# Expert products of a mixture layer with the weights stationary and token blocks of 160

## Chip, cores and metric

The kernel runs on one core of one Trainium2 chip. The metric is the device time of one execution in microseconds (us). Before the change it is 2639.73 us, the median of 3 runs (2639.56 to 2641.23).

## What is computed

One decoder layer over 2048 tokens of width 1024, all in float32: a layer norm, an input projection, a short convolution, a causal stick-breaking attention (8 heads of 64), an output projection with a layer norm, and a mixture of 32 experts of width 512 with two experts for each token. The change is in the mixture. Of the reference, its heart is:

```python
def expert_block(args):
    xblk, e = args
    a = jnp.matmul(xblk, w_gate[e])       # tokens x 1024 by 1024 x 512
    u = jnp.matmul(xblk, w_up[e])         # tokens x 1024 by 1024 x 512
    return jnp.matmul(jax.nn.silu(a) * u, w_down[e])   # tokens x 512 by 512 x 1024
```

The 2 x 2048 choices are sorted by expert and each expert's share is padded up to whole blocks. The results go to `y_dram` by slot, and the last stage gathers two rows of it for each token and adds them with their weights.

The routing of the reference, computed on the reference's own inputs, gives the 32 experts these numbers of tokens, in order: 109 136 116 133 121 138 102 129 134 148 137 117 145 108 110 149 119 111 103 101 142 124 121 99 147 117 125 129 148 153 183 142. In blocks of 128 that makes 16 experts of one block and 16 of two, 48 blocks. In blocks of 160 it makes 31 experts of one block and one of two (the one with 183 tokens), 33 blocks.

## The kernel before

The stages follow one another with a barrier between them: `norm_input`, `project`, `attend`, `mix`, `route`, `experts`, `combine`. In each, every engine has its own program, and semaphores order them.

Precision is kept by splitting: a float32 matrix is cast to float32r (`hi`, by ScalarE), the remainder is `lo` (a subtraction, by VectorE or GpSimd), and a product is the sum of three matmuls, hi x hi, hi x lo and lo x hi.

`route` (line 1043) finds for each token its experts and positions on VectorE, one dependent operation after another. With one-hot matrices `row_hot` (lines 1233) and `block_hot` (1235, 1237) TensorE makes the table `slots` (matmuls at 1134, copy at 1241): column b holds the tokens of block b.

`experts` (line 1244) walks the blocks with `in_order`: for each expert its blocks but the last without, and the last with, the preparation of the next expert's weights (`following`). For one block, a "slot":

- TensorE (`slot` in the last program of `experts`): the gate product, `product(gate_ps, tok_tr, gate, ...)`, then the up product in two halves of 256 columns, with the transposed tokens stationary and the weights moving; transposes of the first half of `hidden` (line 1482), of the next block's tokens (line 1454), and of the second half of `hidden`; then the down product with `hid_tr` stationary into two banks. All three products are line 1462.
- ScalarE: silu (1385), the cast of the next gate weights (1372), casts of the transposed hidden (1390) and tokens (1376), the cast of the next up weights, the copy of the result (1396), the cast of the next down weights, and the result's DMA to `y_dram` (1401).
- VectorE: `low(gate, following, 0)` (1411) stands ahead of the product of silu and up (1433); then the low halves of hidden (1437) and tokens (1416), and the rest of the gate and up splits.
- GpSimd: the gather of the block after next (1336, 1339) once the next block's tokens are turned, then the low half of the down weights in two pieces (1346).
- SyncE: loads gate, up and down weights of the next expert, each 2 MB, each once both halves of the preceding expert's are split (1323). At the end it writes zeros to the blocks of `y_dram` that no expert used (1328).

The core of the product is this:

```python
for k in range(h * pieces // 2, (h + 1) * pieces // 2):
    for a, b in ((0, hi), (0, lo), (1, hi)):
        mm = pe.matmul(out, stationary[a][:, k, :], b[w][:, k, cols], ...)
```

The second operand of `pe.matmul` is the stationary one, the third moves. Each call becomes a weight load (LDWEIGHTS) and a MATMUL.

Of the kernel before, what the change touches and what calls it, by code (L numbers as in the profile page):

```python
# [22 lines left out]
F32 = mybir.dt.float32  # L23
# [6 lines left out]
P = 128  # L30
# [14 lines left out]
SLOT_BLOCKS = (SEQ * TOP_K + EXPERTS * P) // P  # L45
SLOTS = SLOT_BLOCKS * P
# [462 lines left out]
def attend(nc, const, w_raw, w_landed, w_out, qk_dram, v_dram, mixed_dram):  # L509
# [32 lines left out]
    with ExitStack() as ctx:  # L542
# [14 lines left out]
        head_out = [m_.sb(f"a_head_out{i}", [HEAD_DIM, BANK]) for i in range(2)]  # L557
        z_ps = [m_.ps(f"a_z_ps{i}", [P, 2, BANK]) for i in range(Z)]
# [16 lines left out]
        out_sent = [m_.sem(f"a_out_sent{i}") for i in range(2)]  # L575

        with nc.Block() as block:

            @block.sync
            def _(sp):  # L580
# [14 lines left out]
                for head in range(HEADS):  # L595
                    for group in range(TG):
                        g = TG * head + group
                        row = D_CONV + head * HEAD_DIM
                        sp.wait_ge(out_ready, g + 1)
                        sp.dma_start(mixed_dram[row:row + HEAD_DIM, group * BANK:(group + 1) * BANK],  # L600
                                     head_out[g % 2][:]).then_inc(out_sent[g % 2], 16)
                    if head + 2 < HEADS:
                        stage_in(head + 2)
                for b in range(2):
                    sp.wait_ge(out_sent[b], 16 * (TG * HEADS // 2))

            @block.gpsimd
# [435 lines left out]
def route(nc, logits, weight, position_id, first_block, more_blocks, idle_blocks, slots, raw, raw_landed, router_b,  # L1043
# [7 lines left out]
    with ExitStack() as ctx:  # L1051
# [28 lines left out]
        row_of, block_of = m.sb("r_row_of", [P, TILES]), m.sb("r_block_of", [P, TILES])  # L1080
        token = m.sb("r_token", [P, TILES])
        count_i, count = m.sb("r_count_i", [P, P], I32), m.sb("r_count", [P, P])
        row_hot = [m.sb(f"r_row_hot{k}", [P, TILES, P]) for k in range(TOP_K)]
        block_hot = [m.sb(f"r_block_hot{k}", [P, TILES, SLOT_BLOCKS]) for k in range(TOP_K)]
# [12 lines left out]
        with nc.Block() as block:  # L1097

            @block.sync
            def _(sp):  # L1100
                load_row(sp, bias[:], router_b, bias_landed)
                for w in range(3):
                    sp.dma_start(raw[w][:], first_weights[w].rearrange("(k p) n -> p k n", p=P)
                                 ).then_inc(raw_landed[w], 16)
# [6 lines left out]
            def _(pool):  # L1111
                pool.iota(falling_i[:], [[-1, GROUPS]], base=GROUPS, channel_multiplier=0).then_inc(pool_const, 1)
                pool.iota(steps_i[:], [[P, TILES]], base=0, channel_multiplier=0).then_inc(pool_const, 1)
# [8 lines left out]
                pool.memset(slots[:, SLOT_BLOCKS:], 0).then_inc(pool_const, 1)  # L1122

            @block.tensor
            def _(pe):
# [5 lines left out]
                for k in range(TOP_K):  # L1131
                    pe.wait_ge(hot_ready, k + 1)
                    for t in range(TILES):
                        mm = pe.matmul(slot_ps[:, 0:SLOT_BLOCKS], row_hot[k][:, t, :], block_hot[k][:, t, :],
# [4 lines left out]
            def _(dve):  # L1139
# [66 lines left out]
                for t in range(TILES):  # L1206
# [8 lines left out]
                step(dve.tensor_scalar(idle_blocks[:], ends[0:1, EXPERTS - 1:EXPERTS], -1.0, float(SLOT_BLOCKS),  # L1215
                                       ALU.mult, ALU.add))
# [3 lines left out]
                step(dve.tensor_scalar(ends[:], ends[:], float(P), None, ALU.mult))  # L1220
                step(dve.tensor_tensor(rank[:], rank_ps[:], before[:, 0:TILES, :], ALU.add))
                step(dve.tensor_tensor(rank[:], rank[:], ends[:].unsqueeze(1).to_broadcast(by_expert), ALU.add))
                for k in range(TOP_K):
# [9 lines left out]
                    step(dve.tensor_tensor(row_hot[k][:], count[:].unsqueeze(1).to_broadcast(rows),  # L1233
                                           row_of[:].unsqueeze(2).to_broadcast(rows), ALU.is_equal))
                    step(dve.tensor_tensor(block_hot[k][:], count[:, 0:SLOT_BLOCKS].unsqueeze(1).to_broadcast(blocks),
                                           block_of[:].unsqueeze(2).to_broadcast(blocks), ALU.is_equal))
                    step(dve.tensor_tensor(block_hot[k][:], block_hot[k][:],
                                           token[:].unsqueeze(2).to_broadcast(blocks), ALU.mult))
                    dve.sem_inc(hot_ready, 1)
                dve.wait_ge(slots_summed, 1)  # L1240
                step(dve.tensor_copy(slots[:, 0:SLOT_BLOCKS], slot_ps[:, 0:SLOT_BLOCKS]))


def experts(nc, const, raw, raw_landed, first_block, more_blocks, idle_blocks, slots, w_gate, w_up, w_down, h1_dram,
# [5 lines left out]

    ident = const["ident"]
    half_cols = D_EXPERT // 2
    with ExitStack() as ctx:
# [3 lines left out]
        block_slots = m.sb("e_block_slots", [P, 1], I32)  # L1261
        tokens = m.sb("e_tokens", [P, D])
        tok_tr = [m.sb(f"e_tok_tr{i}", [P, KC, P], F32R) for i in range(2)]
        gated = m.sb("e_gated", [P, D_EXPERT])
        hidden = m.sb("e_hidden", [P, D_EXPERT])
        hid_tr = [m.sb(f"e_hid_tr{i}", [P, FC, P], F32R) for i in range(2)]
        result, zero = m.sb("e_result", [P, D]), m.sb("e_zero", [P, D])
        tok_ps = m.ps("e_tok_ps", [P, KC, P])
        gate_ps = m.ps("e_gate_ps", [P, D_EXPERT])

        half_ps = [m.ps(f"e_half_ps{i}", [P, 2, half_cols]) for i in range(2)]
# [417 lines left out]
```

## Time and profile before

| | |
|---|---|
| median of 3 runs | 2639.73 us |
| the profiled execution | 2644.83 us, span 2643.3 us |
| TensorE busy | 2207.0 us (83% of the span) |
| VectorE, ScalarE, GpSimd busy | 1387.3, 1232.6, 889.9 us |
| granted TensorE clock, mean | 0.924 |
| first gate matmul to end of the last down matmul | 1530.15 to about 2496.15 us: 966 us |

Stages, by their first and last rows: norm and projection to 645 us, attention 645 to 1200, output projection and norm to 1452, routing to 1520, experts 1520 to 2501, combination to the end. "Busy" of TensorE counts a matmul until its modelled end, and matmuls overlap, so its rate is read from the distance between starts and not from the mean duration.

### The profile page before, as it was taken

The page shows a single profiled execution, that of the slowest core. Times are in us where ns is not written, and L with a number is a line of the kernel's source. Part 1 is how long each engine was busy: PE and PEld are TensorE (multiplying, and loading weights), DVE is VectorE, ACT ScalarE, POOL GpSimd, SP SyncE. Part 2 cuts the span into 40 slices and gives each one's busy share as a digit, 9 for nine tenths or more (in the row PEclk, how much of TensorE's full clock was granted, in tenths as well). Part 3 has the DMA queues.
Part 4 walks back from the last instruction along what each step waited for, and adds up shares of the span by engine and source line. Part 5 has one row for each costly group of instructions (what it writes and reads, how often), then busy time and mean ns, then how long its engine had stood idle before and what let it go on. Part 6 is the DMA issues. An engine that isn't in the chain of part 4 may idle for free. (4 is left out here: it accounts for less than half of the span.)

```text
span 2643.3 us, 34911 instructions
## 1 busy us (share of the span) xinstructions
PE 2207.0 (83%) x11980; PEld 1889.2 (71%) x11981; DVE 1387.3 (52%) x1537; ACT 1232.6 (47%) x1453; POOL 889.9 (34%) x645
## 2 busy tenths in 40 slices
PE   2599999997899999995999389999998898899700
PEld 2488888885777777774888378888887787788600
DVE  7411222222788888885665644444444545534288
ACT  3211110000788888883343055555655656655332
POOL 4200000000666666660111033342343434333276
PEclk8799999998999999997999589999999999999955
DMA  5344331112533333302332266675777878766585
GB/s 222 104 122 123 105 97 46 40 40 62 151 73 72 73 72 73 72 9 84 113 116 81 104 238 244 252 261 221 263 268 276 314 270 317 261 244 247 225 295 185
DMA packets 177259, 425.30 MB, mean 161 GB/s; under 512 B 10144, under 2 KB 42912, under 8 KB 173088
## 3 DMA queue, kind: packets, MB, share of 16 engines
q1 hardware_dynamic: 151232, 333.50, 37.8%
q0 software_dynamic: 15408, 56.11, 6.6%
q10 hardware_dynamic: 10544, 34.74, 3.3%
q8 instruction: 42, 0.69, 0.1%
q14 instruction: 33, 0.27, 0.0%
HBM read 332.03 MB, written 92.27 MB: 161 GB/s over the span
## 5 line engine op out<-in xcount | busy, mean ns | idle before, releaser
L479 PE MATMUL p_proj_ps<-h_tr,p_w_hi 128*128 128x512 f32 x1536 | 476.4, 391 | 11.8 <-DVE p_w_lo L363 11.8
L1411 DVE TENSOR_TENSOR e_w_lo<-w_raw,e_w_hi 128x2048 fp32r<-128x2048 f32 x128 | 308.7, 2454 | 294.8 <-ACT e_w_hi L1372 294.8
L625 POOL TENSOR_TENSOR a_share<-a_share,a_left 128x512 f32<-128x512 f32 (+2 forms) x320 | 331.7, 1041 | 209.8 <-DVE a_left L690 201.2
L1372 ACT CAST e_w_hi<-w_raw 128x2048 fp32r<-128x2048 f32 x192 | 356.0, 1907 | 91.3 <-PEq L74 54.6
L1346 POOL TENSOR_TENSOR e_w_lo<-w_raw,e_w_hi 128x2048 fp32r<-128x2048 f32 x64 | 300.0, 4711 | 230.1 <-ACT e_w_hi L1372 230.1
L479 PEld LDWEIGHTS p_proj_ps<-h_tr,p_w_hi 128*128 128x128 f32 x1536 | 288.7, 189 | 71.9 <-issue 12.4
L479 PE MATMUL p_proj_ps<-h_tr,p_w_lo 128*128 128x512 f32 x768 | 299.9, 391 | 0.0
L1462 PE MATMUL e_half_ps<-e_w_hi,e_tok_tr 128*128 128x256 f32 x1536 | 280.2, 281 | 0.0
L1462 PE MATMUL e_out_ps<-e_w_hi,e_hid_tr 128*128 128x512 f32 x768 | 265.7, 418 | 0.0
L690 DVE TENSOR_TENSOR_SCAN a_left<-a_keep,a_left,a_zero_ps 128x513 f32<-128x513 f32 x192 | 239.9, 1270 | 26.4 <-ACT a_keep L671 26.4
L1462 PE MATMUL e_gate_ps<-e_w_hi,e_tok_tr 128*128 128x512 f32 x768 | 250.7, 398 | 2.4 <-DVE e_tok_tr L1416 2.4
L1462 PEld LDWEIGHTS e_half_ps<-e_w_hi,e_tok_tr 128*128 128x128 f32 x1536 | 239.1, 188 | 2.2
L1462 PE MATMUL e_half_ps<-e_w_lo,e_tok_tr 128*128 128x256 f32 x768 | 215.7, 281 | 0.0
L753 PE MATMUL a_tr_ps<-ident,a_share 128*128 128x128 f32 x1088 | 160.0, 275 | 33.4 <-DVE a_wts_lo L700 31.0
L320 POOL DMA_DIRECT2D p_w_raw<-w_in_in x25 | 22.3, 893 | 476.6 <-DVE p_w_lo L363 447.4
L1462 PEld LDWEIGHTS e_out_ps<-e_w_hi,e_hid_tr 128*128 128x128 f32 x768 | 153.4, 200 | 38.7
L1462 PEld LDWEIGHTS e_gate_ps<-e_w_hi,e_tok_tr 128*128 128x128 f32 x768 | 145.2, 189 | 38.0 <-issue 2.8
L753 PEld LDWEIGHTS a_tr_ps<-ident,a_share 128*128 128x128 f32 x1088 | 122.4, 140 | 64.1 <-issue 28.1
L479 PEld LDWEIGHTS p_proj_ps<-h_tr,p_w_lo 128*128 128x128 f32 x768 | 144.8, 189 | 30.6
L664 ACT ACTIVATE a_share<-a_z_ps 128x1024 f32<-128x1024 f32 (+1 forms) x160 | 153.5, 959 | 18.7 <-PE a_z_ps L741 18.7
L1462 PE MATMUL e_out_ps<-e_w_lo,e_hid_tr 128*128 128x512 f32 x384 | 157.9, 411 | 0.0
L671 ACT ACTIVATE a_keep<-a_z_ps 128x1024 f32<-128x1024 f32 (+1 forms) x160 | 156.2, 976 | 0.0
(217 smaller groups left out, 3989.3 us busy)
## 6 DMA issues: line engine op xcount, KB each, us to landing
w_raw<-w_gate_in SPq DMA_DIRECT2D x32, 2048.0 KB, 10.3
w_raw<-w_up_in SPq DMA_DIRECT2D x32, 2048.0 KB, 11.5
w_raw<-w_down_in SPq DMA_DIRECT2D x32, 2048.0 KB, 8.6
y_scratch<-e_result ACTq DMA_DIRECT2D x48, 512.0 KB, 7.6
qk_scratch<-p_qk_out SPq DMA_DIRECT2D x32, 512.0 KB, 3.7
p_w_raw<-w_in_in POOLq DMA_DIRECT2D x25, 512.0 KB, 4.8
n_rows<-x_in SPq DMA_DIRECT2D x4, 2048.0 KB, 16.9
h_scratch<-n_rows SPq DMA_DIRECT2D x16, 512.0 KB, 2.6
```

Source lines behind the costliest of these rows:

```text
L320: pool.dma_start(w_raw[parity][:], w_in[:, bass.ds(col, P)].rearrange("(k p) c -> p k c", p=P)).then_inc(w_landed[parity], 16)
L479: last = pe.matmul(proj_ps[tg][:], w[parity][:, k, :], h[:, k, tg * BANK:(tg + 1) * BANK], start=n == 0, stop=n == len(terms) - 1)
L625: pool.tensor_tensor(share_now, share_now, left[n % E_BUFS][:, i, after], ALU.mult).then_inc(weighted, 1)
L664: act.activation(share[n % S_BUFS][:, :, 0:w], z_ps[n % Z][:, :, 0:w], ACT.Sigmoid).then_inc(share_ready, 1)
L671: act.activation(keep[n % K_BUFS][:, :, 0:w], z_ps[n % Z][:, :, 0:w], ACT.Sigmoid, scale=-1.0).then_inc(keep_ready, 1)
L690: dve.tensor_tensor_scan(left[n % E_BUFS][:, i, 0:w][:, ::-1], keep[n % K_BUFS][:, i, 0:w][:, ::-1], zero_ps[:, 0:1].to_broadcast([P, w]), ...
L753: mm = pe.transpose(tr_ps[i][:, kt, :], share[n % S_BUFS][:, i, kt * P:(kt + 1) * P], const["ident"][:])
L1346: pool.tensor_tensor(part(lo[down], h), part(raw[down], h), part(hi[down], h).bitcast(F32), ALU.subtract).then_inc(lo_ready[down], 1)
L1372: act.copy(part(hi[w], h), part(raw[w], h)).then_inc(hi_ready[w], 1)
L1411: dve.tensor_tensor(part(lo[w], h), part(raw[w], h), part(hi[w], h).bitcast(F32), ALU.subtract).then_inc(lo_ready[w], 1)
L1462: mm = pe.matmul(out, stationary[a][:, k, :], b[w][:, k, cols], start=k == 0 and a == 0 and b is hi, stop=k == pieces - 1 and a == 1)
```

## The change

In `experts`, the roles in the three products are swapped: the weights (128 x 128 pieces) are stationary, and the transposed tokens or hidden values move, 160 columns at a time. So the hidden values come out transposed and need no turn, while the down product comes out transposed and is turned back to rows. A block has 160 tokens, gathered as two halves of 80. The weights are split in quarters and loaded in halves. The zeroing of `y_dram` moves into `attend`: three writes of 512 KB behind each of the first 25 results there (73 writes in all), on the queue of SyncE, from a new tile that GpSimd clears at the start. `route` makes tables of 80 rows by 116 halves.

```diff
-SLOT_BLOCKS = (SEQ * TOP_K + EXPERTS * P) // P
+HALF = 80
+BLOCK = 2 * HALF
+SLOT_BLOCKS = SEQ * TOP_K // BLOCK + EXPERTS + 1
+HALVES = 2 * SLOT_BLOCKS
...
+                        sp.wait_ge(zero_row_ready, 1)
+                        for row, rows in clears[per_group * g:per_group * (g + 1)]:
+                            sp.dma_start(y_dram[row:row + rows, :], zero_row[0:rows, :]).then_inc(y_cleared, 16)
...
+                pool.memset(zero_row[:], 0.0).then_inc(zero_row_ready, 1)
```

`route`, on VectorE, for each of the two choices:

```diff
-                    for part_of, operand, operation in (
-                            (row_of, P - 1, ALU.bitwise_and),
-                            (block_of, P.bit_length() - 1, ALU.logical_shift_right)):
-                        step(dve.tensor_scalar(slot_id[:], position_id[k][:], operand, None, operation))
-                        step(dve.tensor_copy(part_of[:], slot_id[:]))
-                    rows, blocks = [P, TILES, P], [P, TILES, SLOT_BLOCKS]
...
+                    step(dve.tensor_scalar(slot_id[:], position_id[k][:], 4, None, ALU.logical_shift_right))
+                    step(dve.tensor_scalar(slot_id[:], slot_id[:], 205.0, None, ALU.mult))
+                    step(dve.tensor_scalar(slot_id[:], slot_id[:], 10, None, ALU.logical_shift_right))
+                    step(dve.tensor_copy(half_of[:], slot_id[:]))
+                    step(dve.scalar_tensor_tensor(row_of[:], half_of[:], -float(HALF), position[k][:], ALU.mult,
+                                                  ALU.add))
+                    rows, halves = [P, TILES, HALF], [P, TILES, HALVES]
```

`experts`, GpSimd and ScalarE:

```diff
+                    for half in range(2):
+                        pool.indirect_dma_start(out=tokens[:, half, :], out_offset=None, in_=h1_dram,
...
                 def slot(block, expert, following):
-                    pool.wait_ge(tok_turned, block + 2)
+                    pool.wait_ge(tok_turned, 3 * block + 6)
                     pool.sem_inc(passed[0], 1)
                     gather(block + 2)
...
+                act.preload_act_table_set("silu_and_others")
...
+                def rows_out(block, j):
+                    if j == 0:
+                        act.wait_ge(result_sent, 16 * block + 16)
+                    act.wait_ge(row_turned, PAIRS * block + j + 1)
+                    act.copy(result[:, :, 2 * P * j:2 * P * (j + 1)], row_ps[0:HALF, :, :]).then_inc(row_copied, 1)
...
+                        for q in range(QUARTERS):
+                            high(gate, following, q)
+                    high_hidden(block, 0)
+                    high_hidden(block, 1)
+                    high_tokens(block + 1, 0)
+                    high_tokens(block + 1, 1)
+                    for j in range(PAIRS - 1):
+                        if following is not None:
+                            if j == 0:
+                                high(up, following, 0)
+                            high(up, following, j + 1)
+                        rows_out(block, j)
+                    high_tokens(block + 1, 2)
+                    rows_out(block, PAIRS - 1)
```

VectorE and TensorE:

```diff
                     if following is not None:
                         low(gate, following, 0)
...
+                        low(gate, following, 1)
+                    gate_up(block, 0)
+                    low_hidden(block, 0)
                     if following is not None:
...
+                        low(gate, following, 2)
+                        low(gate, following, 3)
+                    gate_up(block, 1)
+                    low_hidden(block, 1)
...
+                        for i in range(2):
+                            cols = slice((2 * h + i) * P, (2 * h + i + 1) * P)
+                            for n, (weights, part) in enumerate(((hi, 0), (hi, 1), (lo, 0))):
+                                mm = pe.matmul(out[:, i, 0:BLOCK], weights[w][:, k, cols], tok_tr[part][:, k, :],
...
+                def turn_rows(block, j):
+                    pe.wait_ge(y_copied, PAIRS * block + j + 1)
+                    pe.wait_ge(row_copied, PAIRS * block + j + 1)
+                    for i in range(2):
+                        for half in range(2):
+                            mm = pe.transpose(row_ps[0:HALF, half, i * P:(i + 1) * P],
...
                 def slot(block, expert, following):
...
                     for h in range(2):
...
+                        from_tokens(gate_ps[h], gate, block, expert, h).then_inc(gate_made, 1)
                     for h in range(2):
...
+                        if h == 1:
+                            pe.wait_ge(gated_ready, 2 * block + 1)
+                        from_tokens(up_ps[h], up, block, expert, h).then_inc(up_made, 1)
+                    turn_tokens(block + 1, 0)
+                    turn_tokens(block + 1, 1)
+                    down_pair(block, expert, 0)
+                    down_pair(block, expert, 1)
+                    turn_rows(block, 0)
+                    down_pair(block, expert, 2)
+                    turn_rows(block, 1)
+                    down_pair(block, expert, 3)
+                    turn_rows(block, 2)
+                    turn_tokens(block + 1, 2)
+                    turn_rows(block, 3)
```

A gate or up product is 2 x 8 x 2 x 3 = 96 matmuls, each down pair 4 x 2 x 3 = 24. `turn_tokens` makes 6, 6 and 4 transposes (16 for a block), `turn_rows` 4 (16 for a block).

## Rows read from the trace of the kernel before

**Rows 1.** The page's part 1: busy us (share of the span) and instructions.

```profile
PE 2207.0 (83%) x11980; PEld 1889.2 (71%) x11981; DVE 1387.3 (52%) x1537; ACT 1232.6 (47%) x1453; POOL 889.9 (34%) x645
```

**Rows 2.** Busy time by stretch, expert stage: us, engines, granted clock, DMA share, GB/s.

```profile
1530.00:2497.00 967.00, 908.17 (x5184) 792.45 (x5184) 437.71 (x367) 558.65 (x476) 355.34 (x160) 0.97 0.72 262
```

**Rows 3.** The queue of SyncE in the expert stage: start us, us, what.

```profile
2052.76 0.37 SPq L1323 DMA_DIRECT2D w_raw<-w_gate_in  x1
...
2075.83 0.37 SPq L1323 DMA_DIRECT2D w_raw<-w_gate_in  x1
...
2385.58 0.37 SPq L1323 DMA_DIRECT2D w_raw<-w_gate_in  x1
...
2422.18 0.37 SPq L1323 DMA_DIRECT2D w_raw<-w_gate_in  x1
```

**Rows 4.** TensorE in order of time, expert stage: start us, us, line, what, [idle before].

```profile
1530.15 0.79 PE L1462 MATMUL e_gate_ps<-e_w_hi,e_tok_tr 128*128 128x512 f32 x1 [2.44 <-DVE e_tok_tr L1416]
...
1537.52 0.40 PE L1462 MATMUL e_gate_ps<-e_w_hi,e_tok_tr 128*128 128x512 f32 x1
1537.75 0.28 PE L1462 MATMUL e_half_ps<-e_w_hi,e_tok_tr 128*128 128x256 f32 x1
1537.87 0.28 PE L1462 MATMUL e_half_ps<-e_w_lo,e_tok_tr 128*128 128x256 f32 x1
...
2092.53 0.44 PE L1482 MATMUL e_half_ps<-ident,e_hidden 128*128 128x128 f32 x2 [3.47 <-DVE e_hidden L1433]
2092.81 1.04 PE L1454 MATMUL e_tok_ps<-ident,e_tokens 128*128 128x128 f32 x8
...
2495.75 0.40 PE L1462 MATMUL e_out_ps<-e_w_hi,e_hid_tr 128*128 128x512 f32 x1
```

**Rows 5.** TensorE in order of time, attention: short float32r matmuls one after another.

```profile
696.18 0.22 PE L777 MATMUL a_out_ps<-a_wts_hi,a_vals 128*128 128x128 f32 x1
696.24 0.27 PE L777 MATMUL a_out_ps<-a_wts_lo,a_vals 128*128 128x128 f32 x1
696.35 0.33 PE L738 MATMUL a_z_ps<-a_keys,a_q_hi 128*128 128x256 f32 x1
696.52 0.28 PE L738 MATMUL a_z_ps<-a_keys,a_q_lo 128*128 128x256 f32 x1
```

**Rows 6.** TensorE in order of time: matmuls of 32 moving columns in the mixing stage.

```profile
1345.77 1.87 PE L1036 MATMUL m_logit_ps<-m_router,m_h_tr 128*128 128x32 f32 x16
```

**Rows 7.** TensorE in order of time, routing, clock at half.

```profile
1504.52 7.09 PE L1134 MATMUL r_slot_ps<-r_block_hot,r_row_hot 128*128 128x64 f32 x32 [15.53 <-DVEq L1239]
```

**Rows 8.** ScalarE, grouped by line, expert stage.

```profile
L1372 ACT CAST e_w_hi<-w_raw 128x2048 fp32r<-128x2048 f32 x190 | 352.3, 1907 | 36.7 <-DMA w_raw<-w_gate_in 36.7
L1376 ACT CAST e_tok_tr<-e_tok_ps 128x1024 fp32r<-128x1024 f32 x48 | 49.0, 1021 | 0.0
L1390 ACT CAST e_hid_tr<-e_half_ps 128x256 fp32r<-128x256 f32 x96 | 35.8, 373 | 196.8 <-PE e_half_ps L1482 196.8
```

**Rows 9.** VectorE, then GpSimd, in order of time, first slot of the expert stage.

```profile
1540.38 5.92 DVE L1411 TENSOR_TENSOR e_w_lo<-w_raw,e_w_hi 128x2048 fp32r<-128x2048 f32 x1 [5.30 <-ACT e_w_hi L1372]
...
1534.24 9.91 POOL L1346 TENSOR_TENSOR e_w_lo<-w_raw,e_w_hi 128x2048 fp32r<-128x2048 f32 x2 [4.47 <-ACT e_w_hi L1372]
```

**Rows 10.** VectorE, grouped by line, expert stage.

```profile
L1416 DVE TENSOR_TENSOR e_tok_tr<-e_tok_ps,e_tok_tr 128x1024 fp32r<-128x1024 f32 x48 | 58.8, 1225 | 23.7 <-ACT e_tok_tr L1376 23.7
L1437 DVE TENSOR_TENSOR e_hid_tr<-e_half_ps,e_hid_tr 128x256 fp32r<-128x256 f32 x96 | 40.8, 425 | 57.7 <-ACT e_hid_tr L1390 57.7
```

**Rows 11.** Busy time by stretch, the busiest of DMA, and the attention stage.

```profile
1591.30:1628.00 36.70, 32.92 (x184) 28.96 (x183) 17.02 (x12) 21.97 (x17) 18.73 (x6) 0.91 0.87 313
...
671.00:1194.00 523.00, 474.39 (x2981) 410.83 (x2979) 423.97 (x508) 430.91 (x664) 329.74 (x318) 1.00 0.28 70
```

**Rows 12.** VectorE and GpSimd in order of time, routing and the first gather.

```profile
1499.59 2.29 DVE L1233 TENSOR_TENSOR r_row_hot<-r_count,r_row_of 128x2048 f32<-128x2048 f32 x1
...
1521.37 1.06 POOL L1339 DMA_INDIRECT e_tokens<-h_scratch,e_block_slots  x1 [0.93 <-POOL e_block_slots L1336]
```

More of the change, by code:

```diff
@@ L1300, in within @@
                 return nc.s_assert_within(block, 0, SLOT_BLOCKS - 2, skip_runtime_bounds_check_because=
-                                          "2 SEQ choices in blocks of 128 and a block for each idle expert "
-                                          "are 63 blocks at most")
+                                          "2 SEQ choices in blocks of 160 and a block for each idle expert "
+                                          "are 57 blocks at most")
             with engine.Fori(0, EXPERTS - 1) as expert:
@@ L1397, in slot @@
                     if following is not None:
-                        high(down, following)
-                    row = act.snap(block * P)
-                    act.wait_ge(result_ready, block + 2)
-                    act.dma_start(y_dram[bass.ds(row, P), :], result[:]).then_inc(result_sent, 16)
+                        for q in range(1, QUARTERS):
+                            high(down, following, q)
                 blocks = in_order(act, slot)
@@ L1448, in _ @@
             def _(pe):
-                pe.sem_inc(result_ready, 1)
-                def turn_tokens(block):
-                    pe.wait_ge(gathered, 16 * block + 16)
-                    for k in range(KC):
-                        mm = pe.transpose(tok_ps[:, k, :], tokens[:, k * P:(k + 1) * P], ident[:])
-                    mm.then_inc(tok_turned, 1)
-                def product(out, stationary, w, expert, pieces, h, cols):
-                    pe.wait_ge(lo_ready[w], 2 * expert + h + 1)
-                    for k in range(h * pieces // 2, (h + 1) * pieces // 2):
-                        for a, b in ((0, hi), (0, lo), (1, hi)):
-                            mm = pe.matmul(out, stationary[a][:, k, :], b[w][:, k, cols],
-                                           start=k == 0 and a == 0 and b is hi, stop=k == pieces - 1 and a == 1)
-                    return mm
@@ L1466, in _, with turn_tokens @@
-                turn_tokens(0)
+                def turn_tokens(block, g):
+                    first, last = TURNS[g]
+                    if g == 0:
+                        pe.wait_ge(gathered, 32 * block + 32)
+                    if g == 2:
+                        pe.wait_ge(tok_ready, 3 * block + 1)
+                    for k in range(first, last):
+                        for half in range(2):
+                            at = (k - first) * BLOCK + half * HALF
+                            mm = pe.transpose(tok_ps[g % 2][:, at:at + HALF], tokens[:, half, k * P:(k + 1) * P],
+                                              ident[0:HALF, 0:HALF])
+                    mm.then_inc(tok_turned, 1)
@@ new lines, in down_pair @@
+                def down_pair(block, expert, j):
+                    if j >= 2:
+                        pe.wait_ge(y_copied, PAIRS * block + j - 1)
+                    for f in range(FC):
+                        if j == 0:
+                            pe.wait_ge(lo_ready[down], QUARTERS * expert + f + 1)
+                            if f % 2 == 0:
+                                pe.wait_ge(hid_ready, 2 * block + f // 2 + 1)
+                        for i in range(2):
+                            cols = slice((2 * j + i) * P, (2 * j + i + 1) * P)
+                            for n, (weights, part) in enumerate(((hi, 0), (hi, 1), (lo, 0))):
+                                mm = pe.matmul(y_tr_ps[j % 2][:, i, 0:BLOCK], weights[down][:, f, cols], hid[part][:, f, :],
+                                               start=f == 0 and i == 0 and n == 0, stop=f == FC - 1 and i == 1 and n == 2)
+                    mm.then_inc(down_made, 1)
```

290 lines of the change are left out of this document (150 added, 140 removed).

## The prediction

> **What bounds the kernel now.** I read the page's part 1 first: TensorE is busy 83% of the span, more than any other engine, and it has as many weight loads as matmuls, 11981 to 11980 [rows 1]. So no matmul goes without a load, also where the next one has the same stationary tile. The windows come next: in the expert stage TensorE is busy 908 of 967 us at a clock of 0.97 [rows 2]. First gate matmul at 1530.15, last down matmul at 2495.75 with 0.40 us to its end [rows 4]: **966 us** for 48 blocks, and that is the stage that the change rewrites.
>
> The queue of SyncE gives the time of one expert, from one gate load to the next. An expert with two blocks takes 36.6 us (2385.58 to 2422.18), 18.3 a block; one with a single block 23.1 (2052.76 to 2075.83) [rows 3]. 16 x 36.6 + 16 x 23.1 is 955, near the 966. The single ones lose 3.47 us waiting for VectorE in `e_hidden`, and part of the time at half clock, as the mean of 0.97 tells [rows 2, 4].
>
> The rate of TensorE is the distance of starts. 512 moving columns: 0.23 us. 256 columns: 0.12 us [rows 4]. A block before is 24 gate and 24 down matmuls of 512, 48 up matmuls of 256 and 12 transposes of 0.11 (8 of them in 1.04 us, less about 0.27 for the last one's own length, is 0.77 for 7 distances) [rows 4, 5]: 48 x 0.232 + 48 x 0.117 + 12 x 0.11 = 18.1 us, against 18.3 seen. The model holds to 1%.
>
> **The change, part by part.** *Blocks.* By the token counts 48 slots become 33. The 48 agree with the trace, which has 48 casts of tokens in the stage [rows 8]. Moving columns fall: before 48 x 36,864, after 33 x 288 x 160, which is 14% fewer. But matmuls rise from 48 x 96 = 4608 to 33 x 288 = 9504, each with its load of 128 x 128.
>
> *What a matmul of 160 columns costs.* No such matmul is in the trace. From below: streaming alone. The step from 512 to 256 is 0.115 us for 256 columns, so 160 would be 0.117 - 96 x 0.00045 = 0.074 us. From above: the load. In attention, four starts in a row are 696.18 (128 columns), 696.24 (128), 696.35 (256) and 696.52 (256) [rows 5]. Streaming would want 0.057 + 0.057 + 0.117 = 0.231 us from the first to the fourth; 0.34 passed, 0.113 for each of the three loads between them. The second matmul is recorded only 0.06 after the first, but the time comes back in the next two, so a recorded start can be ahead of its weights. Matmuls of only 32 columns start 16 in 1.87 us [rows 6]: less 0.25 for the last one's length, that is 1.62 for 15 distances, 0.108 each. In routing, with the clock at half, 64 columns: 32 in 7.09 us, less 0.45, is 0.214 each [rows 7], twice 0.107. All three say that a load takes about 0.11 us, that the next can't begin before the last matmul has taken its weights, and that it hides only behind a matmul longer than that. 256 columns just hide it, 160 don't. I take **0.110 us**, nearest to the float32r row and the 32-column row, with 0.107 and 0.115 as ends. A page of the Trainium skill, TensorE: Matmul & The Clock Gate (LDWEIGHTS), puts a load at its columns divided by 1.2, 107 ns for 128, whatever the matmul; by it the slot below would be 34.3 + 0.4 us instead of 35.6.
>
> *One slot after, TensorE.* Products 288 x 0.110 = 31.7 us. Transposes: 16 of tokens and 16 of result rows, at 0.11 like those of before [rows 4] (their load or their float32 stream is as long): 3.5 us. Sum 35.2.
>
> *Waits in it.* Casts on ScalarE: 1907 ns for 2048 columns, 1021 for 1024, so 0.16 + 0.00086 a column [rows 8]. VectorE: 1225 for 1024 and 425 for 256, 0.16 + 0.00104 a column [rows 10]. Laid out from the slot's start: gate ends at 10.6, up at 21.1. The last quarter of hidden needs product (0.49), cast (0.43), subtraction (0.49) and some 0.3 of semaphores: 22.8. TensorE turns tokens till 22.4 and has half of down pair 0, till 23.7, before it needs that: covered. If VectorE is 1 us later, TensorE is late by 0.1. VectorE's gate splits: ScalarE casts the next gate from 11.4 to 15.3, VectorE subtracts quarters of 1.22 each from 12.4 and is through at 19.8, before up's second half. In the last part ScalarE must copy pair 2's rows (turned at 34.3, plus 0.16, plus 0.60 for 512 columns) before `turn_rows` 3, which TensorE reaches at 34.7 after 4 token turns: a wait of 0.4. In all **35.6 us**. ScalarE has about 18 us of work in a slot, VectorE 15, GpSimd 12; all fit. The wait of before (3.47) goes, as VectorE's next gate splits end before it is needed.
>
> *GpSimd and VectorE.* While GpSimd ran two splits (1534.24, 9.91 us) a VectorE split that takes 2.29 otherwise [rows 12] at the same size took 5.92 and ended 2 us after them [rows 9]: one stands still for the other. After the change GpSimd splits the down weights from about 2.7 to 12.2 us of a slot, and VectorE's first gate quarter is ready at 12.4. No clash; a rival below has one.
>
> *Loads from memory.* 6.3 MB of weights, 0.66 gathered, 0.66 stored for each slot of 35.6 us is 214 GB/s; a stretch before moved 313 [rows 11]. Every load is asked for at least 20 us before its cast. Cost nothing; at a slot of 24 us it would be the bound.
>
> *Zeroing in attention.* 38 MB in 73 writes over 523 us adds some 73 GB/s to 70, with a DMA share of 0.28 before [rows 11]. SyncE passes three writes more after each result; head loads behind them are two heads ahead. The clear on GpSimd is hidden by the first head's load. The 16 writes at the end of the experts were hidden too. Cost 0 to 5 us.
>
> *Routing and first slot.* `row_hot` shrinks from 2048 columns (2.29 us) to 1280 (1.49), `half_hot` twice from 1024 to 1856 columns (+0.87 each) and one small operation more: +1.1 us a choice, +2.2. A second gather for each block costs GpSimd about 1 us [rows 12], on the path once. Total +3.
>
> **The sum.** 33 x 35.6 = 1175 us; less 966 is +209; plus 3 is **+212**. The profiled execution took 2644.8 us with a span of 2643.3; the median is 5 us below it. So 2856.8 for a profiled run and **2852 us** for the median.
>
> **Rivals.** *A, faster: the load hides.* If the loads of a run of short matmuls overlap fully, a matmul costs 0.074 and the place that decides is the product loop. For it: the recorded 0.06 us between two matmuls of 128 columns, and the 14% fewer columns. Against it: [rows 5 to 7]. The slot: 21.5 + 3.5, and now VectorE's gate splits fall on GpSimd's (until 12.2), so the second half of hidden is ready at 19.6 where TensorE wants it at 16.5: 3 us more, 28.0. 33 x 28.0 = 924, -42 + 3: **2601 us** (25 to 29 a slot: 2500 to 2635). It turns the sign once a matmul costs under (29.2 - 3.9) / 288 = 0.088 us. The same page (Back-to-back issue gap) has a sustained 81 ns for 128 columns and 131 for 512, some 85 for 160, which would be about 28.4 us a slot and 2615 us. The trace has 231 ns for 512, so it disagrees at one end. Chance 0.10.
>
> *B, one load for two.* hi x hi and hi x lo stand together with the same stationary tile. Were the second load free, a triple would be 0.22 + 0.074: slot 32.2, 33 x 32.2 = 1063, **2740 us**. Against it: before, the gate order also has equal neighbours and has all its loads [rows 1]. Chance 0.03.
>
> *C, the clock.* If the granted clock fell to its half level, loads are 0.213 [rows 7] and the slot 68 us: 3930 us in full, +109 us for each tenth of the stage. For it: in routing it stood at half although 32 matmuls ran without a break [rows 7]. Against it: no stall like the 3.47 us is left in the slot, and the attention stage with its transposes kept 1.00 [rows 11]. Chance 0.03. That the change doesn't do what it says (block numbers) has under 0.01; the counts fix it.
>
> **From the cases to the numbers.** The forecast has 0.84. Its own ends: 0.107 and no wait gives 34.2 a slot, 1129, 2803 us; 0.115 for all 320 and 1.5 us of waits give 38.3, 1264 and with 5 us in attention 2943. I state 2800 to 2930, which leaves out A, B, C and a sliver of the top: 0.2. A measurement of this kernel can tell about 0.2% (5 us) from no change. Faster 0.10 is A; slower 0.89; 0.01 lies between.
>
> **What would show it.** In the profile after: 33 result stores; product matmuls of 160 columns starting 0.107 to 0.115 us apart; gate loads 35 to 37 us apart, nearly all alike; TensorE with hardly an idle gap in the stage and clock near 1.0; DMA near 215 GB/s; experts some 1175 us long and all other stages within 5 us. I am wrong if those starts are 0.075 to 0.09 apart, if the slot has an idle gap over 2 us, or if the clock in the stage is under 0.95.

## The result, and the profile after

After the change the kernel takes **3965.69 us** (median of 4 runs, 3963.97 to 3965.91), against 2639.64 before (4 runs, 2639.11 to 2641.23). The ratio is 1.5021, with 1.4995 to 1.5047 as its 95% interval. So it is slower, as forecast, but by 1326 us and not by 212, far outside the range.

Part 1 of the page after, the granted clock of part 2, one group of part 5 and two of part 6:

```profile
span 3964.2 us, 46883 instructions
PE 3518.1 (89%) x17364; PEld 3286.1 (83%) x17365; DVE 1428.0 (36%) x1790; ACT 1215.6 (31%) x1725; POOL 925.7 (23%) x715
PEclk9999998999998985555555555555555555555555
L1529 PE MATMUL e_mid_ps<-e_tok_tr,e_w_hi 128*128 128x160 f32 x4224 | 1330.1, 416 | 49.9 <-issue 49.9
y_scratch<-e_result ACTq DMA_DIRECT2D x33, 640.0 KB, 6.1
y_scratch<-a_zero_row SPq DMA_DIRECT2D x72, 512.0 KB, 5.2
```

There are 33 result stores, as the token counts said. Loads still equal matmuls, as in [rows 1]. The line to look at is that of the clock: from the slice in which the expert stage begins it stands at 5 tenths to the end. The granted clock has two levels in these rows, 1.00 (full) and 0.50 (half). The windows of that stage and of attention (columns as in [rows 2]) say the same:

```profile
1530.00:3812.00 2282.00, 2220.72 (x10560) 2191.17 (x10560) 477.01 (x616) 541.10 (x743) 389.19 (x229) 0.50 0.32 104
671.00:1195.00 524.00, 472.12 (x2978) 409.30 (x2977) 423.98 (x507) 430.88 (x665) 329.60 (x317) 1.00 0.46 143
```

Before, the stage had 0.97 [rows 2]. TensorE is now busy 97% of it at half speed. VectorE, ScalarE and GpSimd are busy 24% or less; none of them holds it back, and DMA moves 104 GB/s. TensorE's timeline, end of slot 1 and start of slot 2:

```profile
1603.70 0.74 PE L1515 MATMUL e_tok_ps<-ident,e_tokens 80*128 80x80 f32 x4
1604.67 1.04 PE L1553 MATMUL e_row_ps<-ident,e_y_tr 128*80 128x128 f32 x4 [0.23 <-ACT e_result L1400]
1607.09 0.71 PE L1529 MATMUL e_mid_ps<-e_tok_tr,e_w_hi 128*128 128x160 f32 x2 [1.37 <-issue]
1607.60 0.41 PE L1529 MATMUL e_mid_ps<-e_tok_tr,e_w_lo 128*128 128x160 f32 x1
1607.82 0.63 PE L1529 MATMUL e_mid_ps<-e_tok_tr,e_w_hi 128*128 128x160 f32 x2
1608.24 0.41 PE L1529 MATMUL e_mid_ps<-e_tok_tr,e_w_lo 128*128 128x160 f32 x1
```

From 1607.60 to 1608.24 three matmuls start in 0.64 us: **0.213 us** each. That is the load at half clock, the figure of [rows 7]. Matmuls whose rate is set by their weight load in this way are called load-bound below. At the slot's end TensorE waits 0.23 us for ScalarE and then stands idle for 1.37 us that the profile puts down to "issue", which means that it saw nothing that TensorE waited for: no tile or transfer is late. The queue of SyncE has the slot's length as the distance of gate loads:

```profile
1838.47 10.70 SPq L1339 DMA_DIRECT2D w_raw<-w_gate_in  x2
...
1907.35 0.37 SPq L1339 DMA_DIRECT2D w_raw<-w_gate_in  x1
```

The slot is 68.9 us long, against the 18.3 a block of [rows 3].

**Where the 1321 us of span went.** The first gate matmul starts at 1534.76, against 1530.15: +4.6 for all earlier stages (zeroing, routing, first gathers). The last turn of rows starts at 3806.50 and ends at 3807.54; that makes 2272.8 us from first to last, against 966: **+1307**. From there to the end it is 156.7 us against 147.2: +9.5. The sum is +1321.

### The profile page after: what moved, and what is told of

Same layout as the page of the kernel before. It is cut to its first block and busy times, and to the rows that moved or that the text cites. A ratio compares the mean times of both kernels' runs of the same rounds, so it can differ in the third digit from the quotient of the medians.

```text
span 3964.2 us, 46883 instructions
## 1 busy us (share of the span) xinstructions
PE 3518.1 (89%) x17364; PEld 3286.1 (83%) x17365; DVE 1428.0 (36%) x1790; ACT 1215.6 (31%) x1725; POOL 925.7 (23%) x715
## 5 line engine op out<-in xcount | busy, mean ns | idle before, releaser
L1529 PE MATMUL e_mid_ps<-e_tok_tr,e_w_hi 128*128 128x160 f32 x4224 | 1330.1, 416 | 49.9 <-issue 49.9
L1529 PEld LDWEIGHTS e_mid_ps<-e_tok_tr,e_w_hi 128*128 128x128 f32 x4224 | 1152.2, 333 | 60.4 <-issue 60.3
L1529 PE MATMUL e_mid_ps<-e_tok_tr,e_w_lo 128*128 128x160 f32 x2112 | 876.5, 415 | 0.0
L1529 PEld LDWEIGHTS e_mid_ps<-e_tok_tr,e_w_lo 128*128 128x128 f32 x2112 | 703.3, 333 | 3.3 <-issue 3.3
L1544 PE MATMUL e_y_tr_ps<-e_hid,e_w_hi 128*128 128x160 f32 x2112 | 670.2, 418 | 0.0
L1544 PEld LDWEIGHTS e_y_tr_ps<-e_hid,e_w_hi 128*128 128x128 f32 x2112 | 577.2, 333 | 1.5
L1448 DVE TENSOR_TENSOR e_w_lo<-w_raw,e_w_hi 128x1024 fp32r<-128x1024 f32 x256 | 306.2, 1218 | 709.4 <-ACT e_w_hi L1384 709.4
L1544 PE MATMUL e_y_tr_ps<-e_hid,e_w_lo 128*128 128x160 f32 x1056 | 438.2, 415 | 0.0
L1384 ACT CAST e_w_hi<-w_raw 128x1024 fp32r<-128x1024 f32 x384 | 378.9, 1046 | 0.0
L1544 PEld LDWEIGHTS e_y_tr_ps<-e_hid,e_w_lo 128*128 128x128 f32 x1056 | 351.6, 333 | 0.0
```

Source lines behind the costliest of these rows:

```text
L1384: act.copy(quarter(hi[w], q), quarter(raw[w], q)).then_inc(hi_ready[w], 1)
L1448: dve.tensor_tensor(quarter(lo[w], q), quarter(raw[w], q), quarter(hi[w], q).bitcast(F32), ALU.subtract).then_inc(lo_ready[w], 1)
L1529: mm = pe.matmul(out[:, i, 0:BLOCK], weights[w][:, k, cols], tok_tr[part][:, k, :], start=k == 0 and i == 0 and n == 0, stop=k == KC - 1 a ...
L1544: mm = pe.matmul(y_tr_ps[j % 2][:, i, 0:BLOCK], weights[down][:, f, cols], hid[part][:, f, :], start=f == 0 and i == 0 and n == 0, stop=f ...
```

## Experiments

The kernel before ran beside each of them and took 2641.0 to 2644.8 us. Where no interval is given, a time is one run. Times of a stage come from the profile.

### 1. Is it only the clock? A dense start, twice the columns, fewer columns

The slot at full clock was asked first, and what holds the clock down. **Dense start**: 48 matmuls of 512 columns ahead of the first slot.

```diff
+                for i in range(48):
+                    pe.matmul(y_tr_ps[0][:].rearrange("p a b -> p (a b)"), hi[gate][:, 0, 0:P],
+                              hi[gate][:, 0, :], start=True, stop=True)
```

> 48 matmuls of 512 columns are put ahead of the first block's gate product. Theory 1 (a run of load-bound matmuls of 160 columns holds the clock at its half level, wherever it starts): the clock is 1.0 for the 48 and falls back in the first block; slots of 68.9 us, total about 3980 us. Theory 2 (the stage merely started at the half level and never had cause to leave it): the clock stays at 1.0, matmuls start 0.110 us apart, slots take 35.6 us, total about 2870 us.

3750.93 us, so neither theory held: the clock was full from about 1533 to 1809.9 us, seven slots, and half from there on. Two gate loads in the full part, two windows, TensorE's waits for "issue" from 1550 to 1800 us (total, times, longest), and its timeline at the point where the clock fell:

```profile
1709.88 5.81 SPq L1339 DMA_DIRECT2D w_raw<-w_gate_in  x2
...
1747.46 5.81 SPq L1339 DMA_DIRECT2D w_raw<-w_gate_in  x2
```

```profile
1570.00:1800.00 230.00, 216.42 (x1961) 214.12 (x1961) 91.56 (x118) 101.96 (x141) 73.97 (x42) 1.00 0.65 198
1811.00:3690.00 1879.00, 1744.34 (x8297) 1721.32 (x8296) 431.95 (x554) 440.07 (x604) 358.67 (x234) 0.50 0.34 110
```

```profile
PE e_mid_ps L1529 <- issue: 10.7, 6, 1.8
```

```profile
1805.38 0.61 PE L1553 MATMUL e_row_ps<-ident,e_y_tr 128*80 128x128 f32 x4 [0.48 <-ACT e_result L1400]
1807.78 0.45 PE L1529 MATMUL e_mid_ps<-e_tok_tr,e_w_hi 128*128 128x160 f32 x2 [1.78 <-issue]
```

The same stream of matmuls runs at 0.112 us each and 37.6 us a slot while the clock is full, and at 68.9 us a slot after it fell. So both levels hold for the same work, and what TensorE did last before the fall was an idle gap of 0.48 + 1.78 us at a slot's end. There had been one of the same length at each of the six ends before, without a fall.

**256 columns** in every product matmul, 96 of them unused:

```diff
-                                mm = pe.matmul(out[:, i, 0:BLOCK], weights[w][:, k, cols], tok_tr[part][:, k, :],
+                                mm = pe.matmul(out[:, i, :], weights[w][:, k, cols], wide(tok_tr[part], k),
```

> Every product matmul moves 256 columns in place of 160 (the 96 more are neighbours or zeros, and their results are not used). Theory 1: the matmul is now as long as its weight load, the clock rises in the first block and a matmul costs 0.117 us at full clock: slot 33.7 + 3.5 + 2, about 39 us, total about 2970 us, though 60% more columns are computed. Theory 2 says the same of the stage only if the first block wakes the clock. Theory 3 (the idle gaps of a slot, some 2 us, hold the clock down): the gaps are still there, so the clock stays at half and the total is 3965 us or more.

3064.83 us: 901 us faster than the changed kernel, with 60% more columns. A slot took 41.05 us instead of the expected 39. The clock rose at 1545; windows of the stage and of a short fall within it:

```profile
1550.00:2900.00 1350.00, 1252.84 (x10434) 1235.36 (x10434) 467.74 (x608) 527.33 (x730) 385.93 (x220) 0.99 0.56 171
1582.80:1586.20 3.40, 3.40 (x20) 3.40 (x19) 0.00 (x0) 1.89 (x2) 3.38 (x3) 0.54 0.89 240
```

The idle gap at a slot's end was there too (0.48 + 1.80 us at the first). The edit also makes each product wait for its whole operand, and TensorE waits up to 0.8 us for VectorE there. The clock fell ten times in the stage, but was back within 4 us each time.

**Corrections of 80 columns**: the two matmuls of each triple with a `lo` operand move half the tokens.

```diff
+    WIDTHS = (BLOCK, HALF, HALF)
...
-                                mm = pe.matmul(out[:, i, 0:BLOCK], weights[w][:, k, cols], tok_tr[part][:, k, :],
+                                mm = pe.matmul(out[:, i, 0:WIDTHS[n]], weights[w][:, k, cols], tok_tr[part][:, k, 0:WIDTHS[n]],
```

> The two correction matmuls of each three (hi x lo and lo x hi) move only the first 80 of the 160 columns, so half of the tokens lack their corrections. Load-bound (all three theories): each matmul still costs 0.213 us, slot 68.9 us, total 3965 us. If the cost followed the moving columns, a slot would lose a third of its product time and the total would be near 3200 us.

3961.44 us, 4 us from the changed kernel with a third of the columns gone. TensorE's timeline:

```profile
1699.76 0.63 PE L1530 MATMUL e_mid_ps<-e_tok_tr,e_w_hi 128*128 128x160 f32 x2
1700.18 0.41 PE L1530 MATMUL e_mid_ps<-e_tok_tr,e_w_lo 128*128 128x80 f32 x1
1700.40 0.63 PE L1530 MATMUL e_mid_ps<-e_tok_tr,e_w_hi 128*128 128x160 f32 x2
1700.82 0.41 PE L1530 MATMUL e_mid_ps<-e_tok_tr,e_w_lo 128*128 128x80 f32 x1
```

The starts are still 0.64 us a triple apart. The load sets the rate, not the columns.

### 2. The old orientation in short pieces

If short matmuls as such hold the clock down, the kernel before must lose it too when its matmuls are cut into pieces of 128 columns:

```diff
+                            for n in range(n_pieces):
+                                mm = pe.matmul(out[:, n * P:(n + 1) * P], stationary[a][:, k, :],
+                                               b[w][:, k, cols.start + n * P:cols.start + (n + 1) * P],
```

> The kernel before, its moving operand cut into pieces of 128 columns: 288 product matmuls a block in place of 96, the same columns in all, tokens stationary as before, 48 blocks. Theory 1: load-bound and at half clock: 300 x 0.213 + 1.5 = 65.4 us a block, 48 x 65.4 = 3139, total about 4810 us. If weights being stationary is what does it: the total stays near 2640 us. Load-bound at full clock (0.110): 48 x 33.5, total about 3280 us.

3327.99 us, near the 3280 that was expected for load-bound work at full clock. The windows have both halves of the answer:

```profile
1535.00:1576.00 41.00, 40.91 (x192) 40.91 (x192) 2.98 (x3) 6.60 (x5) 9.14 (x2) 0.50 0.30 112
1580.00:3175.00 1595.00, 1588.87 (x14150) 1580.78 (x14149) 412.05 (x359) 542.85 (x465) 336.64 (x157) 1.00 0.44 155
```

192 matmuls without a break, 41 us at 0.213 us each, did not raise the clock. It rose at about 1578.8 us, right behind 12 float32 transposes of 128 columns (TensorE's timeline; the fourth row is the down product already):

```profile
1576.11 0.65 PE L1486 MATMUL e_half_ps<-ident,e_hidden 128*128 128x128 f32 x2
1576.55 1.91 PE L1454 MATMUL e_tok_ps<-ident,e_tokens 128*128 128x128 f32 x8
1578.25 0.63 PE L1486 MATMUL e_half_ps<-ident,e_hidden 128*128 128x128 f32 x2
1578.54 0.74 PE L1464 MATMUL e_out_ps<-e_w_hi,e_hid_tr 128*128 128x128 f32 x4
```

And then it held for 1595 us of the same short matmuls, 33.95 us a block. So the orientation is not the cause, and my first theory, that load-bound work always runs at half clock, falls: in these stretches load-bound work kept a full clock and did not bring it back. The Trainium skill, TensorE: Matmul & The Clock Gate (Part 1: The HAM clock gate), says that "the default state is throttled, and activity releases the throttle", and that the time of activity counts and not the number of matmuls; the 41 us here, and the 2273 us of the changed kernel, show activity that did not release it. The measurement decides.

In this kernel no idle gap between blocks is over 0.3 us once the clock is full. That left a new question: what took the clock in the dense-start kernel?

### 3. Filling the end of the slot

**24 dense matmuls** (512 columns) ahead of the last turn of rows:

```diff
                     turn_tokens(block + 1, 2)
+                    for i in range(24):
+                        pe.matmul(y_tr_ps[0][:].rearrange("p a b -> p (a b)"), hi[down][:, 0, 0:P],
+                                  hi[down][:, 0, 0:BANK], start=True, stop=True)
                     turn_rows(block, 3)
```

> After the change, plus 24 matmuls of 512 columns in each slot, ahead of the last turn of result rows, into a bank that is free; nothing is put ahead of the first slot. If half clock is all that is wrong and a dense run wakes the clock while load-bound matmuls only keep it: the first slot is at half (about 80 us), then slots are 37.6 (as the first seven with the dense run ahead of the stage) + 24 x 0.231 - 0.5, about 42.6 us, total about 3120 us. If the clock falls back inside each slot: over 3700 us.

**12 dense matmuls** from a tile of their own, behind the last turn of rows and so in the idle gap:

```diff
                     turn_rows(block, 3)
+                    pe.wait_ge(y_copied, PAIRS * block + PAIRS)
+                    for i in range(12):
+                        pe.matmul(y_tr_ps[0][:].rearrange("p a b -> p (a b)"), fill[:, 0:P], fill[:],
+                                  start=True, stop=True)
```

> After the change, plus 12 matmuls of 512 columns behind the last turn of result rows of each slot, where TensorE otherwise stands idle for 1.4 to 1.8 us between slots. They fill the idle gap, so a slot costs 37.6 + 12 x 0.231 - 1.6 = 38.8 us at full clock, total about 3000 us. If the idle gap at the slot's end has no part in the clock, this run loses it as the run with 48 matmuls ahead of the stage did, and the total is over 3500 us.

They took 3052.84 and 2988.62 us. Each ran at half clock for its first slot, got the clock at 1601.6 and 1604.7 us, in the first run of dense matmuls at that slot's end, and kept it to the stage's end. Of the second, the dense matmuls of the first slot's end and three windows:

```profile
1601.97 4.32 PE L1586 MATMUL e_y_tr_ps<-e_fill 128*128 128x512 f32 x12
```

```profile
1590.00:1600.00 10.00, 10.00 (x49) 9.88 (x49) 1.94 (x3) 1.81 (x3) 0.00 (x0) 0.50 0.33 105
1605.00:1610.00 5.00, 5.00 (x42) 4.78 (x40) 0.00 (x0) 1.73 (x2) 4.98 (x4) 1.00 1.00 338
1610.00:2800.00 1190.00, 1175.00 (x10306) 1154.96 (x10305) 448.90 (x581) 507.34 (x701) 371.53 (x213) 1.00 0.63 190
```

Its slots are 38.35 us. Work of 12 x 0.23 = 2.8 us that computes nothing lengthens the slot by 0.75 us, as most of it lies in the gap, and takes 977 us off the kernel. It is the fastest version of the new orientation here, and still about 350 us slower than before.

**Which is it, dense work or the closed gap?** A dense start and load-bound matmuls (160 columns) in the gap, 24 and then 48 of them a slot:

```diff
+                    for i in range(24):
+                        pe.matmul(y_tr_ps[0][:, 0, 0:BLOCK], fill[:, 0:P], fill[:, 0:BLOCK], start=True, stop=True)
```

> After the change with the 48 dense matmuls ahead of the stage, and 24 matmuls of 160 columns (load-bound themselves) behind the last turn of result rows, so that the idle gap between slots is filled, but with nothing dense in the stage. If the idle gap is what took the clock away in the run with the dense start alone: it stays at full, slots 37.6 + 24 x 0.112 - 1.6 = 38.7 us, total about 2985 us. If load-bound work is lost to the half level in time whatever the gap: the clock falls after some slots and stays down, total over 3400 us.

> As the run with 24 matmuls of 160 columns behind the last turn of rows, but 48 of them: the 24 were through before the loop's overhead at the slot's end was, so 1.5 us of idle time were left at full clock, and the clock fell there. If that idle time is what takes the clock: no idle time is left, the clock stays at full from the dense start on, slots 37.6 + 48 x 0.112 - 2 = 41 us, total about 3060 us. If load-bound work loses the clock without any idle time: total over 3500 us.

With 24: 3945.72 us. They did not fill the gap; 1.26 us of idle time were left at the first slot's end, and there the clock went. Windows with the first slot, the half-clock part behind it, and one of three spells of about 44 us with the clock back; then the timeline at the first slot's end and at the start and end of that spell:

```profile
1535.00:1580.00 45.00, 42.26 (x363) 40.92 (x361) 14.77 (x19) 15.50 (x22) 9.78 (x6) 1.00 0.47 153
1585.00:1860.00 275.00, 274.31 (x1311) 272.71 (x1311) 57.29 (x73) 62.11 (x85) 40.54 (x23) 0.50 0.33 104
1865.00:1908.00 43.00, 40.34 (x365) 39.91 (x364) 15.21 (x20) 19.87 (x28) 14.70 (x10) 1.00 0.61 189
```

```profile
1577.75 1.73 PE L1590 MATMUL e_y_tr_ps<-e_fill 128*128 128x160 f32 x14
1580.73 0.45 PE L1533 MATMUL e_mid_ps<-e_tok_tr,e_w_hi 128*128 128x160 f32 x2 [1.26 <-issue]
...
1868.64 0.45 PE L1533 MATMUL e_mid_ps<-e_tok_tr,e_w_hi 128*128 128x160 f32 x2 [1.30 <-issue]
...
1908.38 0.45 PE L1533 MATMUL e_mid_ps<-e_tok_tr,e_w_hi 128*128 128x160 f32 x2 [1.25 <-issue]
```

With 48: 3068.38 us. Between slots the idle time left is at most 0.6 us at a time, and the clock never fell (window, and waits on TensorE from 1550 us on):

```profile
1540.00:2900.00 1360.00, 1332.50 (x12034) 1322.50 (x12033) 467.29 (x607) 527.11 (x731) 391.29 (x224) 1.00 0.56 172
```

```profile
PE e_row_ps L1557 <- ACT e_result L1402: 15.5, 32, 0.5
PE e_mid_ps L1533 <- issue: 10.5, 30, 0.6
```

The two kernels differ in 24 short load-bound matmuls a slot and in nothing else: 877 us. The 24-matmul kernel lost the clock four times, each time within 1.1 us after an idle gap of 1.24 to 1.26 us at a slot's end; the other had 32 such ends with gaps of at most 0.6 us and lost it at none. So the clock is lost at the idle gap, and load-bound work keeps it when no such gap interrupts it. The length of the gap alone does not decide: at the three ends where the clock had just come back, gaps of 1.28 to 1.33 us left it alone, as six gaps of 2.3 us had in the dense-start kernel, and 1.5 us ahead of the first slot in the kernel with 48. Each of these kernels was run once. All three returns came at a slot's end, right behind the turns in float32; most such ends at half clock brought none.

### 4. What the rest of the change costs

**Only the zeroing** moved into attention, everything else as before:

> The kernel before with only the zeroing moved into attention (64 writes of 512 KB, two behind each result, none at the end of the experts). The prediction put the moved zeroing at 0 to 5 us: 2640 to 2645 us. If head loads or results queue behind the writes, 10 us or more.

2645.26 us (10 runs), ratio 1.0012 (1.0003 to 1.0022): about 3 us.

### 5. What the kernel before has left

**VectorE's `low(gate, following, 0)` behind the hidden values**, against the stall of 3.47 us in [rows 4]:

```diff
-                    if following is not None:
-                        low(gate, following, 0)
                     dve.wait_ge(gated_ready, block + 1)
...
                     if following is not None:
+                        low(gate, following, 0)
                         low(gate, following, 1)
```

> The kernel before, with VectorE's first split of the next gate weights moved behind its work on hidden and tokens. The 3.47 us stall of TensorE in each of the 16 one-block experts, and the half clock behind it, should go: about 3 us of stall and 1.5 us of half clock each, less up to 1 us for a later gate split: 40 to 75 us, so 2565 to 2600 us. If the stall only moves to the next gate product, 2630 us or more.

2661.84 us (4 runs), ratio 1.0082 (1.0065 to 1.0099). A miss: the wait moved and grew. Waits on TensorE (total, times, longest), first before, then with the edit:

```profile
PE e_half_ps L1482 <- DVE e_hidden L1433: 54.7, 15, 3.8
...
PE e_half_ps L1461 <- DVE e_w_lo L1411: 50.1, 16, 3.1
PE e_out_ps L1461 <- issue: 18.6, 6, 4.8
```

**Weight loads in halves**, as the change has them, and then with it **the second half of the down split on VectorE** instead of GpSimd:

```diff
-                    for h in range(2):
-                        pool.wait_ge(hi_ready[down], 2 * expert + h + 1)
-                        pool.tensor_tensor(part(lo[down], h), part(raw[down], h), part(hi[down], h).bitcast(F32),
-                                           ALU.subtract).then_inc(lo_ready[down], 1)
...
+                def low_down(expert):
+                    dve.wait_ge(hi_ready[down], 2 * expert + 2)
+                    dve.tensor_tensor(part(lo[down], 1), part(raw[down], 1), part(hi[down], 1).bitcast(F32),
+                                      ALU.subtract).then_inc(down_second, 1)
```

> The kernel before, weights loaded in halves, each half as soon as its own split is done. The gate's first half is asked for some 7 us earlier, so its cast no longer waits for it, but GpSimd's two splits still hold VectorE until about 2 us before hidden is wanted: the stall of 3.47 us shrinks by 1 to 2 us in 16 experts, 2610 to 2640 us. If the loads don't matter at all: 2640 us.

> As the run with halves, and VectorE takes the second half of the down split from GpSimd, so that GpSimd holds VectorE for 4.6 us less in each expert. The stall of 3.47 us should be under 1 us and the half clock behind it gone: 16 x (2.5 to 4.5) us, so 2570 to 2600 us. If VectorE becomes late itself (2.3 us more for each expert): 2640 us or more.

Halves alone: 2642.16 us (10 runs), ratio 1.0002 (0.9992 to 1.0011), no change, where 2610 to 2640 was expected; the stall stays at 58.2 us in 16 times. With the split shared: **2588.63 us** (4 runs), ratio 0.9801 (0.9785 to 0.9817), faster than both kernels. Its waits and its window of the stage:

```profile
PE e_half_ps L1501 <- DVE e_hidden L1448: 19.0, 15, 1.3
```

```profile
1530.00:2438.00 908.00, 887.01 (x5177) 768.44 (x5175) 576.48 (x397) 552.86 (x473) 208.87 (x128) 1.00 0.76 277
```

Before, the same wait is 54.7 us in 15 times with 3.8 us for the longest; it falls to 1.3 each. Gate loads of one-block experts are 19.9 us apart (2012.66 to 2032.59), against 23.1 in [rows 3], and 16 x 3.2 is 51 us, the whole gain. That is more than the 2.4 us that the stall loses; the rest goes with the clock, which is 1.00 in the stage instead of 0.97. The split that stands ahead of VectorE's product takes 2.28 us here, with no GpSimd split beside it, where it took 3.91 us in such an expert before, with GpSimd's second split still running. The Trainium skill, SBUF — State Buffer (Who interferes with whom), says that a VectorE instruction with two inputs in SBUF contends with a GpSimd instruction that reads SBUF, and calls the pair of ports they share "an exclusive lock". The trace agrees.

## Why the prediction was wrong, point by point

- **Blocks and counts**: right. 33 slots, 9504 product matmuls, a load for each.
- **The cost of a matmul, load-bound**: right. Forecast 0.110 us; measured 0.112 at full clock and 0.213 at half, and a third of the columns taken away changed nothing. Rival A (0.074) and rival B are excluded by the same rows. The Trainium skill, TensorE: Matmul & The Clock Gate (LDWEIGHTS), puts a load of 128 columns at 128 / 1.2 = 107 ns; the trace agrees within 5% at full clock, and at half the measured value is twice that.
- **The clock: this step failed.** The prediction said "clock near 1.0" and gave rival C 0.03. C's price was right (0.213, slot 68 us, 3930 us, against 0.213, 68.9 and 3966); its chance was wrong, and so was its picture of a clock that falls: here it never rose in the stage. I asked what could take the clock away inside a slot and found no long stall. I did not ask what it is when the stage begins. It is half, as routing had it [rows 7]. The first two windows here are of the kernel before, the third is of the changed one:

```profile
1530.00:1534.00 4.00, 3.85 (x9) 3.08 (x10) 3.43 (x3) 4.00 (x3) 0.00 (x0) 0.50 1.03 384
1534.00:1538.00 4.00, 4.00 (x19) 3.23 (x19) 1.08 (x1) 3.29 (x4) 3.76 (x1) 0.95 0.84 262
...
1534.00:1538.00 4.00, 2.42 (x10) 2.42 (x11) 1.43 (x2) 3.39 (x4) 3.36 (x2) 0.50 0.97 311
```

The kernel before got its clock within 5 us of its first gate matmul, while matmuls of 512 columns ran. I took for granted that any busy stretch would do that. That [rows 7], 32 short matmuls in a row at half clock, spoke against it I wrote down and then outweighed with attention's 1.00, which only shows that the clock can be kept.
- **Waits in the slot**: 0.4 us forecast, 0.5 found. "TensorE with hardly an idle gap" was wrong: at the slot's end another 1.4 to 1.8 us pass ("issue"). The last wait releases only four transposes, so nothing is queued ahead of the instructions of the loop's end. Before, the down matmuls of 512 columns stood there. With the 0.112 us a matmul, this makes the slot at full clock 37.6 us and not 35.6, and it is at this gap that the clock was lost in experiments 1 and 3.
- **Zeroing, routing, first gathers**: right. 0 to 5 and 3 us forecast; 3 us for the zeroing alone, 4.6 for all together.
- **All other stages within 5 us**: wrong at one place. Between the last row copy and the combination there are 9.4 us more than before. The last gather, of tokens that no slot uses, waits for the last turn of tokens, and that now stands at the slot's very end: it is issued at 3808.76, 13.3 us ahead of the next stage; before, it was issued 4.7 us ahead of TensorE's end. This is read from the timelines and wasn't tried.
- **VectorE, GpSimd, DMA**: no wait for any of them, as forecast. At 37.6 us a slot DMA moves 198 GB/s, against 215 forecast.

An estimate from the seven slots at full clock in experiment 1: 33 x 37.6 = 1241 us for the stage, +275, with 4.6 and 9.5 some 2929 us, the top of the range. By it 289 of the 1326 us come from one load for each 160 columns and the slot's end, and the other 1037 from the clock.

**What stays open.** Why some idle gaps at full clock left the clock alone and others took it (six and one of 2.3 us in the dense-start kernel, three and four of about 1.3 us in the kernel with 24 matmuls), and what of the float32 turns brings it back, isn't settled. That the change's matmuls could have fewer loads, with 320 moving columns under one load, wasn't tried.

## What to carry to other kernels

Cost short matmuls by their loads, not their columns, and price them at both levels of the clock whenever the stage begins at the lower one: ask which work will raise it. Keep TensorE's queue full over the end of a loop, by putting a long product behind the last wait; here about a microsecond of idle time in each slot decided over 877 us. Where GpSimd and VectorE both subtract from SBUF to SBUF, look at the longest instruction of each while the other runs, before moving anything else: giving one of GpSimd's to VectorE was worth about 2% of the kernel before.

## What the hardware showed that I had not expected

- A full clock did not come in long stretches of load-bound matmuls that began at half (41 us without a break in the old orientation, 2273 us in the changed kernel), but stayed through the same work once it was there (1595 and 1360 us).
- Idle time of 0.6 us at a time between slots never took it in the 33 slots of the kernel with 48 matmuls in the gap; 1.26 us did at the first end of the kernel with 24.
- With 256 columns, just enough to hide the load, the clock rose and after each short fall came back: more columns ran 901 us faster.
- A load takes 0.108 [rows 6] to 0.112 us at full clock and 0.213 at half, so the clock gate slows the loads as much as the matmuls.
